# Eight conv weight slabs on GpSimd's DMA queue, the residual summed in PSUM, a token-major last store, and x loaded in two pieces

### What does this kernel compute?

```python
def conformer_conv(h, w_pw1, b_pw1, w_dw, b_dw, norm_gain, w_pw2, b_pw2):
    z = h @ w_pw1 + b_pw1
    a, g = jnp.split(z, 2, axis=-1)
    z = a * jax.nn.sigmoid(g)
    z = lax.conv_general_dilated(z, w_dw[:, None, :].astype(z.dtype), window_strides=(1,),
                                 padding=[(CONV_WIDTH - 1, 0)],
                                 dimension_numbers=('NWC', 'WIO', 'NWC'),
                                 feature_group_count=CONV_CH) + b_dw
    z = jax.nn.silu(rms_norm(z, norm_gain))
    return z @ w_pw2 + b_pw2

# peer_layer, for one block of tokens
q = (xb @ w_q).reshape(T, PEER_HEADS, 2, PEER_HALF)
s = jnp.einsum('thcd,chnd->thcn', q, sub_keys)
...                                     # top 16 of 128 x 128 pairs: idx, gate
act = jax.nn.gelu(jnp.einsum('thkd,td->thk', expert_u[idx], xb))
return jnp.einsum('thk,thkd->td', gate * act, expert_v[idx])

for layer in range(DEPTH):
    h = rms_norm(x, ...)
    x = x + parallel_gmlp_mla(h, ...)   # layer 0; layer 1: conformer_conv
    h = rms_norm(x, ffn_norm[layer])
    x = x + peer_layer(h, ...)
```

### What does the change do?

GpSimd now issues the slabs 8 to 15 of pw1 as two DMAs of four slabs each, on the queue of the gathers, right after it has issued the last gather of layer 0. SyncE skips them; when the last gather but one has landed it issues keys1, then pw2 and w_q1. The residual goes into the PSUM sum of a PEER layer by eight matmuls with the identity ahead of the first `value`; so what is transposed at the end of layer 0 is already the new residual stream, VectorE's gains and ScalarE's squares read it from PSUM, and ScalarE copies it to SBUF beside. Layer 1 has no transposes and no additions at its end: VectorE copies the sum from PSUM, and that is stored token-major; the host puts the rows in order. x is loaded in two pieces (chunks 0 to 1 and 2 to 7) instead of five. Five warming matmuls at the end of layer 0 are spread one by one.

```diff
--- before.py
+++ after.py
@@ -79,18 +79,20 @@
 RING = 21
 PICK_AT = (0, 6)
 PW1_EARLY = 8
+POOL_SLABS = KC * 2 - PW1_EARLY
+PER_POOL_DMA = 4
 SUMMED = (0, 2, 1, 4, 3, 6, 5, 7)
 WARM_BEHIND = {5: 3, 6: 2}
 POOL_CHUNKS = (1, 3, 5)
 SLAB = 1024
-X_CUTS = (0, 1, 2, 4, 6, KC)
+X_CUTS = (0, 2, KC)
 UV = 8
 WV = 4
 COLS = 4
 PAD = 60
 H_AT = 7
 REST_AT = 6
-WARM_AT_END = {11: 1, 12: 1, 13: 1, 14: 2}
+WARM_AT_END = (10, 11, 12, 13, 14)
 
 CONSTS = [("conv_cols", 5 * KC), ("lat_gain", QCH + KVCH), ("col_gain", 2), ("gm_bias", 4 * SLOT),
           ("halo", 1), ("set_mask", 2 * SETS), ("group_sel", 2 * GROUPS), ("tok_mask", 4 + 4), ("v_gain", 4),
@@ -308,6 +310,10 @@
             n = first[name] + k
             return ring[:, n % RING, 0:plan[n][2]]
 
+        def by_pool(n):
+
+            return 0 <= n - first["pw1"] - PW1_EARLY < POOL_SLABS
+
         def last_of(name):
 
             n = first[name]
@@ -343,6 +349,10 @@
         def queries_of(layer):
             return q_heads[:, 0:LISTS * SLOTS[layer]].rearrange("p (l k) -> p l k", k=SLOTS[layer])
 
+        def window_turned():
+
+            return bank[2][:, :].rearrange("p (c t k) -> p t c k", t=2, k=SLOT)
+
         def conv_tile(c):
             return conv_prod[:, c % 4, :].rearrange("p (t k) -> p t k", k=TAPS)
 
@@ -365,10 +375,13 @@
         def _(sp):
             sp.dma_start(gains[:, :], t["gains"]).then_inc(S("in_gains"), 16)
             for n, (name, k, width) in enumerate(plan):
-                if n == first["pw1"] + PW1_EARLY:
+                if n == first["pw2"]:
 
                     g = GROUPS * STEPS[0] - 2
                     sp.wait_ge(S(f"uv_landed{g % UV}"), 16 * (g // UV + 1))
+                    sp.dma_start(keys[:, :, :], t["keys1"]).then_inc(S("in_keys1"), 16)
+                if by_pool(n):
+                    continue
                 if n >= RING:
 
                     sp.wait_ge(S("slab_used"), n - RING + 1)
@@ -383,12 +396,8 @@
                     sp.dma_start(gm_w, t["gm_w"]).then_inc(S("in_gmw"), 16)
                 if n == first["w_out"]:
                     sp.dma_start(keys[:, :, :], t["keys0"]).then_inc(S("in_keys0"), 16)
-                if n == first["pw2"]:
-
-                    sp.wait_ge(S("scored"), STEPS[0])
-                    sp.dma_start(keys[:, :, :], t["keys1"]).then_inc(S("in_keys1"), 16)
-            sp.wait_ge(S("y_added"), 2)
-            sp.dma_start(t["out"], x_own[:, :, :]).then_inc(S("stored"), 16)
+            sp.wait_ge(S("y_out"), 2)
+            sp.dma_start(t["out"], y_tok[:, 0:D * OWN // P]).then_inc(S("stored"), 16)
             sp.wait_ge(S("stored"), 16)
 
         @block.gpsimd
@@ -471,10 +480,23 @@
                                                gate_t[:, sg, :].unsqueeze(2).broadcast_to([P, GROUPS, COLS]),
                                                tok_mask[layer].unsqueeze(1).broadcast_to([P, GROUPS, COLS]),
                                                ALU.mult).then_inc(S("gate_spread"), 1)
+                if layer == 0:
+
+                    for k in range(PW1_EARLY, PW1_EARLY + POOL_SLABS, PER_POOL_DMA):
+                        n = first["pw1"] + k
+                        pool.wait_ge(S("slab_used"), n + PER_POOL_DMA - RING)
+                        at = n % RING
+                        assert at + PER_POOL_DMA <= RING
+                        pool.dma_start(ring[:, at:at + PER_POOL_DMA, :], t["pw1"][k:k + PER_POOL_DMA].rearrange("k p c -> p k c")
+                                       ).then_inc(S(f"slabs_pooled{k}"), 16)
 
 
         def slab_ready(pe, n):
-            pe.wait_ge(S(f"slab_landed{n % RING}"), 16 * (n // RING + 1))
+            if by_pool(n):
+                k = n - first["pw1"] - PW1_EARLY
+                pe.wait_ge(S(f"slabs_pooled{PW1_EARLY + k // PER_POOL_DMA * PER_POOL_DMA}"), 16)
+            else:
+                pe.wait_ge(S(f"slab_landed{n % RING}"), 16 * sum(not by_pool(m) for m in range(n % RING, n + 1, RING)))
 
         def keep_warm(pe, n, where):
 
@@ -600,14 +622,21 @@
                                   start=True, stop=True)
                 a.then_inc(S("h_spread"), 1)
 
-            def value(n, q, first_one, last_one):
+            def residual(x):
+
+                for tile in range(P // slots):
+                    for c in range(D * slots // P // P):
+                        pe.matmul(bank[0][tile * slots:(tile + 1) * slots, c * P:(c + 1) * P], x[:, tile * (D * slots // P // P) + c, :],
+                                  ident[:, :], start=c == 0, stop=False)
+
+            def value(n, q, last_one):
 
                 pe.wait_ge(S("wv_ready"), n + 1)
                 width = D * slots // P
                 at = PAD - PER_GATHER[layer] * q
                 for tile in range(P // slots):
                     a = pe.matmul(bank[0][tile * slots:(tile + 1) * slots, 0:width], wv[:, n % WV, at:at + slots],
-                                  uv[n % UV][:, D + width * tile:D + width * (tile + 1)], start=first_one, stop=last_one)
+                                  uv[n % UV][:, D + width * tile:D + width * (tile + 1)], start=False, stop=last_one)
                 a.then_inc(S("uv_used"), 1)
 
             if layer:
@@ -644,17 +673,20 @@
                     if nxt:
                         broadcast(*nxt)
                     if layer == 0 and step == STEPS[0] - 1 and m in WARM_AT_END:
-                        keep_warm(pe, WARM_AT_END[m], 1)
-                    value(n, q, step == 0 and m == 0, nxt is None)
+                        keep_warm(pe, 1, 1)
+                    if step == 0 and m == 0:
+                        residual((x_own if layer else x_win)[:, :, :])
+                    value(n, q, nxt is None)
             if layer == 0:
                 keep_warm(pe, 1, 1)
 
+            if layer:
+                return
             pe.wait_ge(S("y_out"), layer + 1)
             for c in range(D * slots // P // P):
                 a = pe.transpose(bank[2][:, c * P:(c + 1) * P], y_tok[:, c * P:(c + 1) * P], ident[:, :])
             a.then_inc(S("y_turned"), 1)
-            if layer == 0:
-                keep_warm(pe, 1, 1)
+            keep_warm(pe, 1, 1)
 
         @block.tensor
         def _(pe):
@@ -944,9 +976,9 @@
                         act.wait_ge(S("wv_zero"), 1)
                     act.activation(wv[:, n % WV, PAD:PAD + COLS], gate_w[:, sg % 2, COLS * q:COLS * (q + 1)], ACT.Copy,
                                    scale=acts[:, n:n + 1]).then_inc(S("wv_ready"), 1)
-            act.wait_ge(S("uv_used"), GROUPS * (STEPS[0] * layer + STEPS[layer]))
-            width = D * slots // P
-            act.activation(y_tok[:, 0:width], bank[0][:, 0:width], ACT.Copy).then_inc(S("y_out"), 1)
+            if layer == 0:
+                act.wait_ge(S("uv_used"), GROUPS * STEPS[0])
+                act.activation(y_tok, bank[0][:, :], ACT.Copy).then_inc(S("y_out"), 1)
 
         @block.scalar
         def _(act):
@@ -1029,7 +1061,11 @@
             act_peer(act, 0)
 
 
-            act_norm(act, 2, x_win[:, :, :], SLOT, (S("n2_h"), 2))
+            act.wait_ge(S("n2_h"), 2)
+            act.activation(sq_win[:, :, :].rearrange("p (t c) k -> p t c k", t=2), window_turned(), ACT.Square).then_inc(S("n2_sq"), 1)
+            act.activation(x_win[:, :, :].rearrange("p (t c) k -> p t c k", t=2), window_turned(), ACT.Copy).then_inc(S("x_win_new"), 1)
+            act.wait_ge(S("n2_ssq"), 1)
+            act.activation(tok_std[:, 2:3], bank[3][:, 66:67], ACT.Sqrt, bias=eps[:, :], scale=1.0 / D).then_inc(S("n2_std"), 1)
             def gates_of(b):
                 blk = BLOCKS["pw1"][0] + b
                 act.wait_ge(S("turned"), blk + 1)
@@ -1191,15 +1227,15 @@
                         dve.tensor_tensor(rest[i][0:rows, :], rest[i][0:rows, :], stack[i][0:rows, :], ALU.subtract).then_inc(S(f"rest{n}"), 1)
                 for step in range(STEPS[layer]):
                     products(step)
-                dve.wait_ge(S("y_turned"), layer + 1)
-                tiles = P // SLOTS[layer]
-                y = bank[2][:, 0:D * SLOTS[layer] // P].rearrange("p (c t k) -> p t c k", t=tiles, k=SLOTS[layer])
+                if layer:
+                    dve.wait_ge(S("uv_used"), GROUPS * sum(STEPS))
+                    dve.tensor_copy(y_tok[:, 0:D * OWN // P], bank[0][:, 0:D * OWN // P]).then_inc(S("y_out"), 1)
+                    return
+                dve.wait_ge(S("y_turned"), 1)
                 for half in range(2):
-                    add_half(x, y, half)
-                    if layer == 0:
-                        gained(2, x, half)
-                    else:
-                        dve.sem_inc(S("y_added"), 1)
+                    c = slice(4 * half, 4 * half + 4)
+                    dve.tensor_tensor(h_win[:, c, :], window_turned()[:, half], norm_gain[:, 2, c].unsqueeze(2).broadcast_to([P, 4, SLOT]),
+                                      ALU.mult).then_inc(S("n2_h"), 1)
 
             def add_half(x, y, half):
 
@@ -1218,9 +1254,9 @@
```

(9 more changed lines are left out.)

### What did one profiled run look like?

One profiled execution on the slowest core, in us unless ns is written; L12 is line 12 of the kernel. 1 busy time (PEld: TensorE's weight loads), 2 busy tenths in 40 slices (PEclk: granted clock), 3 DMA queues, 4 the chain that ended last, 5 costly groups with the idle time before them and its releaser, 6 DMA issues.

```text
span 470.4 us, 5050 instructions; the slowest of 8 cores (457.9 to 470.4 us)
## 1 busy us (share of the span) xinstructions
PE 327.5 (70%) x1733; PEld 113.2 (24%) x1733; DVE 237.7 (51%) x613; ACT 131.4 (28%) x359; POOL 115.2 (24%) x178
## 2 busy tenths in 40 slices
PE   4999878657895486747848667798854262866665
PEld 2433434434110111102101111265521111111110
DVE  0733662883564854385544344459215259564343
ACT  2153551652221322123211111154321332321111
POOL 2300000060352143312432330026002342353200
PEclk9999999967798689756995798998985666595555
DMA  7999999879999999999999999699992999999993
GB/s 206 328 332 330 340 335 327 281 229 321 316 317 308 343 334 341 302 345 345 334 317 328 332 341 341 170 284 347 344 355 87 318 319 350 345 336 343 342 353 145
DMA packets 27451, 145.92 MB, mean 310 GB/s; under 512 B 3232, under 2 KB 3616, under 8 KB 15136
## 3 DMA queue, kind: packets, MB, share of 16 engines
q0 software_dynamic: 13600, 98.57, 62.8%
q1 hardware_dynamic: 13824, 47.01, 30.4%
HBM read 145.44 MB, written 0.13 MB: 309 GB/s over the span
## 4 chain that ended last, share of the span: by engine, by line
DMA 35%; PE 33%; DVE 17%; ACT 6%; issue 5%; SPq 2%; another core or an unknown queue 1%; POOL 0%; DVEq 0%; POOLq 0%; ACTq 0%
DMA sb_arena<-uv,sb_idx 29%; PE wide L504 9%; PE bank L609 8%; DVE sb_junk L1181 6%; DMA sb_ring<-w_q 4%; PE wide L599 4%; PE bank L668 2%; SPq L379 2%; DMA sb_ring<-w_in 2%; PE bank L670 1%; ACT sb_wv L945 1%; PE bank L558 1%; PE bank L685 1%; ACT sb_acts L938 1%; PE wide L527 1%
## 5 line engine op out<-in xcount | busy, mean ns | idle before, releaser
L1181 DVE SCALAR_TENSOR_TENSOR sb_junk<-wide,sb_arena 128x1024 bf16<-128x1024 f32 x96 | 117.6, 1225 | 127.4 <-DMA sb_arena<-uv,sb_idx 87.7
L609 PE MATMUL bank<-sb_arena,sb_wv 128*64 128x512 f32 (+1 forms) x512 | 114.6, 649 | 70.0 <-ACT sb_wv L945 69.2
L462 POOL DMA_INDIRECT sb_arena<-uv,sb_idx x96 | 91.9, 957 | 260.3 <-PE bank L609 164.1
L599 PE MATMUL wide<-sb_stack,sb_sel 96*128 96x512 bf16 x192 | 73.4, 473 | 6.5 <-issue 6.5
L938 ACT ACTIVATE sb_acts<-sb_dots 128x1 f32<-128x1 f32 x96 | 19.5, 203 | 182.9 <-DVE sb_junk L1181 182.4
L504 PE MATMUL wide<-sb_ring,sb_h_win 128*64 128x256 f32 (+1 forms) x384 | 45.9, 438 | 10.5 <-DMA sb_ring<-w_q 5.9
L609 PEld LDWEIGHTS bank<-sb_arena,sb_wv 128*64 128x64 f32 (+1 forms) x512 | 20.5, 142 | 130.9 <-ACT sb_wv L945 125.9
L599 PEld LDWEIGHTS wide<-sb_stack,sb_sel 96*128 96x128 bf16 x192 | 12.4, 105 | 87.9 <-issue 68.9
L504 PEld LDWEIGHTS wide<-sb_ring,sb_h_win 128*64 128x64 f32 (+1 forms) x384 | 23.3, 144 | 27.2 <-DMA sb_ring<-w_q 7.9
L945 ACT ACTIVATE sb_wv<-sb_gate_w,sb_acts 128x4 f32<-128x4 f32 x96 | 28.5, 297 | 3.1
L580 PE MATMUL bank<-sb_consts,sb_scratch 128*128 128x16 f32 x12 | 3.1, 337 | 26.6 <-DVE sb_scratch L1162 26.6
(11 more groups left out here) (245 smaller groups left out, 337.2 us busy)
## 6 DMA issues: line engine op xcount, KB each, us to landing
sb_ring<-w_q SPq DMA_DIRECT2D x32, 512.0 KB, 18.5
sb_ring<-pw SPq DMA_DIRECT2D x24, 512.0 KB, 14.8
sb_ring<-w_in SPq DMA_DIRECT2D x8, 512.0 KB, 15.5
sb_ring<-w_out SPq DMA_DIRECT2D x8, 512.0 KB, 19.7
sb_ring<-w_in SPq DMA_DIRECT2D x8, 336.0 KB, 8.3
sb_keys<-keys SPq DMA_DIRECT2D x2, 1024.0 KB, 19.0
sb_arena<-uv,sb_idx POOLq DMA_INDIRECT x96, 18.2
sb_ring<-mla_w_uq SPq DMA_DIRECT2D x3, 384.0 KB, 16.0
```

The source lines that it names most:

```text
L462: pool.indirect_dma_start(uv[n % UV][0:r, :], None, t[f"uv{layer}"], bass.IndirectOffsetOnAxis(ap=idx[0:r, sg, q:q + 1], axis=0)).then_inc ...
L599: a = pe.matmul(wide[n % 2][:, cols], sel[layer][:, col * P:(col + 1) * P], stack[which][:, cols], start=True, stop=True)
L609: a = pe.matmul(bank[0][tile * slots:(tile + 1) * slots, 0:width], wv[:, n % WV, at:at + slots], uv[n % UV][:, D + width * tile:D + width ...
L1181: dve.scalar_tensor_tensor(out=junk[:, :], in0=wide[n % 2][:, :], scalar=1.0, in1=uv[n % UV][:, 0:D], op0=ALU.mult, op1=ALU.mult, accum_ou ...
```

### How long did it take before?

| what | before |
| --- | --- |
| time, median of 3 runs | 473.69 us |
| profiled execution, its own time | 472.18 us |
| its span on the slowest core (core 5) | 470.4 us |
| spans of the eight cores | 457.9 to 470.4 us |
| PE, DVE, ACT, POOL busy | 327.5, 237.7, 131.4, 115.2 us |
| DMA | 145.92 MB, mean 310 GB/s |
| gathers' queue (q0), SyncE's queue (q1) | 98.57 MB, 47.01 MB |
| DMA share of the chain that ended last | 35% |
| PE share of that chain | 33% |

### What was predicted before the run?

The prediction took DMA to bound the stretch from layer 0's last gathers to layer 1's first scores. Gains of 4.6 + 0.3 + 1.5 - 0.3 = 6.1 us gave 467.6 us, 8 times in 10 between 465.2 and 470.6.

### Did it help?

New time over old: 1.005, so close to no change.

The changed kernel takes 476.05 us (median), and the kernel before 473.64 us beside it. The ratio is 1.005, with a 95% interval of 1.0034 to 1.0066. The ratios in this document compare undisturbed executions only, so one of them can differ from the quotient of two medians.

What follows compares the result with a forecast made beforehand.

Steps and rivals of the forecast that it cites:

- The step that failed: From layer 0's last gathers to layer 1's first scores: filling idle DMA lands w_q1 earlier, scores at about 344, 4.6 us gained.
- The gap: Drain of layer 0's gathers: five slices 930 GB/s short in all, 5.6 us of idle DMA, closed by 4 MB of pw1.
- The residual in PSUM: On the way into pw1: one addition (0.4 us) goes, eight matmuls (1.3 us) fall in TensorE's waiting; 0.3 us gained at most.
- The tail: Kernel's end: one copy replaces ScalarE's copy, transposes and two additions; store issued at about 466.7 instead of 468.24, 1.5 us earlier.
- x in two pieces: At the first matmul: starts 0.3 us later and gives nothing back.
- The way to a slower kernel: GpSimd's last four slabs land with all 9 MB at 325 us; last pw1 block 7 us late, about 475 us; slower 0.04.

### Why was the prediction wrong?

The forecast was 467.6 us, faster by 1.3%; the kernel took 476.05 us and was slower by 0.5%.

The main cause is the landing of GpSimd's second group of four pw1 slabs. It shares the DMA engines with the keys1, pw2 and w_q1 transfers of SyncE and lands at 325.4 us, after TensorE has finished the third pw1 block at 320.6. TensorE waits 4.97 us, and the last block runs at 6.5 us instead of 3.7. With the slabs put back on SyncE and the rest of the change kept, the kernel took 471.58 us, ratio 0.9963 to before; with the slabs alone added to the kernel before, 476.69 us, ratio 1.0106.

**The step that failed: closing the idle DMA gap brings w_q1 and the scores of layer 1 some 4.6 us forward, with the convolution done at 338.50 us as before.** The engines no longer fell idle, and w_q1 was there in time, but the scores came at 355.39 us instead of 349.02 (slowest cores), where about 344 had been forecast. The step took it for granted that the pw1 slabs, which the convolution needs first, stay early as well. They were moved from the head of SyncE's queue to a second queue that runs beside it, while 5 MB needed later (keys1 and pw2) took their place at the head. While both queues had work they shared the rate equally: from 308.5 to 316.7 us the slabs got 1.33 MB (162 GB/s) and SyncE's transfers 1.31 MB. With SyncE held back the slabs moved at 404 to 416 GB/s. The Trainium skill says of this, in the page "DMA: Bandwidth & Descriptors", section "Queues, rings and completion order", that each DMA engine takes packets in turn from the queues that have work for it; by that rule, two loaded queues of like packets get half each, and the trace agrees, with these 1.33 and 1.31 MB. The convolution ended at 349.99 us on the slowest core instead of 338.50, 11.5 us later, of which 3.7 us had been lost before pw1 began. So the bound changed from w_q1 to the convolution, and the idle DMA time moved to 352 to 364 us, where the engines are busy 2% instead of 29%.

**The last tenth of the slabs.** Half of the rate alone would not have made the slabs late. At 316.7 us nine tenths of their 4.2 MB had moved, and at 162 GB/s the last 0.39 MB would have been there at about 319 us, before TensorE wanted the last block at 320.6. The last tenth took 8.7 us, and a group counts as landed only with its last piece. The mean over the cores is 8.6 us (5.9 to 11.6), against 3.8 us with SyncE held back and 2.2 us when GpSimd also issued the slabs only after the last gather had landed. So both the work of SyncE beside the slabs and the gathers ahead of them stretch it. Why a few pieces stay so far behind the rest is open.

**The gap, taken as 5.6 us of DMA time.** The engines were busy all through it, but in bytes below the usual 340 GB/s the changed kernel was still short by 3.1 us of transfers, where the kernel before was by 5.6. What slows the transfers there was not tried.

**The group of four.** One semaphore for four slabs makes the first matmul of a block wait for the last slab. With eight DMAs of one slab each, the last of which landed at 324.3 us, hardly earlier than the 325.4 of the second group, the longest wait fell from 5.4 us to 2.6 us and the kernel took 471.93 us, ratio 0.9982. So the late landing becomes a loss mainly through the grouping.

**What was left out: work behind the gathers slows the gathers.** The slabs were taken to run in the gap only. The last dot product of layer 0 comes 20.9 us after the last gather's issue in the kernel before (mean of 8 cores, 20.2 to 21.7), 23.2 us in the changed one (21.9 to 23.7), and 22.5 with the slabs alone. With SyncE held back until the slabs had landed it was 22.7 us; when GpSimd besides issued them only after the last gather had landed, it was 20.8. These two kernels differ in nothing else, so about 2 us of the closed gap were paid for by the gathers. With the slabs back on SyncE it was 21.6 us, spread over 18.4 to 23.5, so a part of the 2.3 us between the kernel before and the changed one may be chance or belong to the rest of the change. Why the engines serve the gathers later was not tried. That last kernel did not win by it: it took 477.67 us, since the gap was back.

**Why removing the wait alone does not give the forecast.** With SyncE held back until the slabs had landed, no core waited for pw1, and the time was that of before (ratio 0.9996). The stretch from the first pw1 matmul to layer 1's first dot product fell from 69.3 to 66.9 us, a gain of 2.4 us where 4.6 had been forecast. But the last gather cost 1.8 us more and the step from the last dot product to pw1 0.7 us more, so from the last gather's issue to layer 1's first dot product it was 95.9 us, against 95.7 before.

**The residual in PSUM, taken as 0.3 us gained: not found.** From the last dot product of layer 0 to the first pw1 matmul it took 5.6 us before and 6.2 after (means of 8 cores), and 6.2 too with the slabs back on SyncE. The eight matmuls, priced at 1.3 us, are spread over 2.8 us, from 114.08 to 116.88 us on the slowest core, beside the first value matmuls. The addition is gone, but in the changed kernel TensorE idles before the last value matmuls, its granted clock is 0.50 there (1.00 before), and one group of four takes 1.98 us for 1.08. That this eats the addition's gain is likely, but was not tried by itself.

**The tail, taken as 1.5 us gained: right.** From the last value matmul's start to the issue of the store it is 1.60 us for 3.13. It is of the size of the gain of the kernel without GpSimd's slabs (ratio 0.9963): 1.5 us of 473 are 0.3%.

**x in two pieces, taken as 0.3 us lost:** the first matmul that is not a warming one starts at 8.35 us instead of 7.84, 0.5 us later (means of 8 cores; 9.94 and 8.87 us on the slowest ones, which are not the same core). It does not reach the gathers: layer 0's first dot product comes at 112.5 us instead of 112.3 on average.

**The way to a slower kernel was named:** if the last four slabs land only with all 9 MB, at 325 us, the kernel takes 475 us. They landed at 325.4 us, and the kernel took 476.05. SyncE's queue had moved 4.8 MB by then, so the condition held as stated. The mechanism and both numbers were in the prediction; a slower kernel got a chance of 0.04. It was put that low though the trace of the kernel before allows an estimate of the condition: 4.2 MB on one of two equally served queues need 2 x 4.2 MB / 340 GB/s = 25 us, which from 299.9 us, when the last gather of layer 0 was used, end at about 325, and TensorE began its last pw1 block at about 317. That this estimate meets 325.4 is in part luck: most of the slabs had moved by 316.7 us, and it was their last tenth that took until 325.4.

**Layer 1's gathers** took 88.0 us on average, for 86.3 before; the other kernels lie between 86.5 and 87.6 whatever was in them. What this last part is due to stays open.

### What carries over to other kernels?

Here the order on one queue was a priority, and a second queue beside it got half of the rate, however early its transfers were issued. So what is needed first should stay ahead of what is needed later on the same queue, or the later work should be issued only when the first can no longer be late. Before a gap in DMA is filled, find when each consumer needs its piece at the shared rate, and let one completion cover only what one consumer step uses. A large transfer lands with its last piece, so its bytes over the rate is too early an estimate: here the last tenth of the slabs took 8.7 us.

### What did the runs show of the hardware?

Transfers queued behind gathers are not free for the gathers, even on the same queue: with 4 MB behind it, the last of them was used about 2 us later (22.7 us after its issue, against 20.8 when the 4 MB were held until it had landed). GpSimd's queue alone carried a plain load at 404 to 420 GB/s, more than the 340 GB/s or so at which gathers and weights ran together. Two loaded queues moved 1.33 and 1.31 MB in the same 8.2 us. The last tenth of a 4.2 MB load took 2.2 us with nothing else on the queues, 3.8 us when it was queued behind gathers, and 8.6 us with a second loaded queue beside it (means of 8 cores).
